# A 1024-token two-layer block on eight cores: six blocks of the first output projection in three passes over halves

## Chip, cores and metric

The kernel runs on the 8 cores of one Trainium2 chip. Every core runs the same program on its own 128 tokens and on the tokens before them that it needs; no core waits for another. The metric is the device time of the slowest core, in microseconds (us), the median of several runs.

## The reference, cut to what matters

```python
# first block
mixed = jnp.concatenate([y_pool, y_sb, y_mem], axis=-1)      # 1024 features
x = x + jnp.einsum('bse,ed->bsd', mixed, w_out[l])           # the first output projection
# second block, layer 0
h = rmsnorm_2(x, ln_g)
b_gate, c_gate, u, z = jnp.split(h @ w_in, 4, axis=-1)
v = c_gate * u
conv = ...                                                   # causal, width 3, one filter per channel
x = x + (b_gate * conv * jax.nn.silu(z)) @ w_out
# second block, layer 1: windowed attention with sinks, gate, output projection
```

`y_pool` is a pooling mixer, `y_sb` a stick-breaking attention of 8 heads, `y_mem` an attention over a memory of 256 tokens; each is multiplied by a gate. All of it is fp32.

## The kernel before

Features lie on the partitions, tokens on the free axis. A weight matrix is cut into blocks of 128 output features; a block is one tile of 128 x 1024 fp32 (512 KB), that is 8 chunks `k` of 128x128. There are 104 blocks in one array. `W` = 258 is the number of columns of a core in the first part: its 128 tokens, 128 before them and two more for the convolution.

Two ways of multiplying a block are used. Most blocks go through `project` (L1702 to L1704): weights and inputs are each split in a high half (rounded to the format fp32r) and a low half (what the rounding lost, also fp32r), and each chunk takes three matmuls, high x high, high x low, low x high. ScalarE makes the high half of a block (`copy_hi`, L635), and then GpSimd the low half (`weight_lo`, L487, in place over the weights that came in). Other blocks, `PLAIN`, are multiplied as they are in fp32. The first output projection (`out1`, L1931) is of this kind before the change: 8 blocks (`B_OUT1` + 0 to 7, numbers 28 to 35) of 8 matmuls each, from the mixed features in `ybuf` (8 chunks x 258). The profile counts each plain fp32 matmul as two.

The order of work around it is written out by hand for each engine:

- TensorE ends the attention (unit 15 of the loop over `UNITS`), then does chunks 0 to 3 of `MIX_ORDER` of block 0, the second pooling product (`pool_mix(1)`), the same chunks of blocks 1, 2 and 3, then the other half of blocks 0 to 3, then blocks 4 to 7. Then comes the convolution layer: 32 blocks (36 to 67) through `project`, of which the first reads its inputs chunk by chunk as they are made (`h1_lo`), and the eight blocks of the second output projection.
- ScalarE, after the attention: `output_low(7)`, `gate_act(7)` (L695), a table load, and then for each block `c` of `out1`: copy the sum scaled (`xl`, L940), copy it plain (`xs`, L941), square that of the block before (L934), and, for `c` = 2 to 5, `copy_hi` of blocks 36 to 39.
- VectorE: the last attention sums, `memory_out(4)` and `(5)`, `pool_out(0)` and `(1)` (L1252), which finish the last chunks of `ybuf`; then for each block `c` of `out1`: add the residual (L1496), wait for ScalarE's two copies, form the low half of the scaled input (L1498, which raises `h1_lo`), and add up the squares of the block before (L1489).
- GpSimd: `gate(7)`, `attention_gate(3)`, then `weight_lo` for blocks 36 to 75 in order.
- SyncE issues the weight transfers in order (L375). The blocks from 28 on lie in six slots, the slots 2, 3, 0, 1, 4, 5 in turn; a block's transfer waits until TensorE is done with the block that had its slot before. Blocks 34 and 35 follow `out1` blocks 0 and 1, blocks 36 and 37 follow blocks 2 and 3, blocks 38 and 39 follow blocks 4 and 5.

The eight results of `out1` lie in the eight PSUM banks; blocks 0 to 3 use the banks that the attention leaves last (scores, turned weights, values), so TensorE waits for `product`, `a_split` and `y_done` before them.

Of the kernel before, what the change touches and what calls it, by code (L numbers as in the profile page):

```python
# [5 lines left out]
F32 = mybir.dt.float32  # L6
F32R = mybir.dt.float32r
U32 = mybir.dt.uint32
ACT = mybir.ActivationFunctionType
ALU = mybir.AluOpType  # L10
# [6 lines left out]
KC = D // P  # L17
# [5 lines left out]
W = BAND + CONV_HALO  # L23
# [5 lines left out]
PAIRS = 4  # L29
# [11 lines left out]
B_K, B_Q, B_V = (0, 7, 12, 17), (1, 8, 13, 18), (2, 10, 15, 20)  # L41
B_MEM = 3
# [5 lines left out]
B_OUT1 = 28  # L48
B_CONV = 36
# [10 lines left out]
SPLIT = B_K2  # L60
# [23 lines left out]
for _n, _b in enumerate(IN_ORDER):  # L84
# [2 lines left out]
    SLOT_LAST[_b] = _same[-1] if _same else None  # L87


PLAIN = B_V + tuple(range(B_MEM, B_MEM + 4)) + tuple(range(B_OUT1, B_OUT1 + KC))  # L90
HALVES_TURN = [sum(SLOT[_a] == SLOT[_b] and _a not in PLAIN for _a in IN_ORDER[:IN_ORDER.index(_b) + 1])
               for _b in range(len(SLOT))]

# [50 lines left out]
    0, 8, 16, 24, 32, 40, 64, 66, 67, 68, 69, 70, 86, 88)  # L144

X_H1_HI, X_H1_LO, X_Y = 0, W, 2 * W
MIX_ORDER = (2, 3, 4, 6, 7, 0, 5, 1)
GATE_ORDER = (2, 3, 4, 6, 7, 5, 0, 1)
GATE_USE = ("sg0", "sg1", "sg2", "mg0", "mg1", "sg3", "pg0", "pg1")
# [43 lines left out]
def build(nc, xT, memT, wall, poolw, consts, vecs, gainq, cnt, win, rope, ropeq, out):  # L193
    ctx = ExitStack()
    with ctx:
        ctx.enter_context(nc.sbuf_tensor("arena", [P, 53120], F32))

        def at(name, kb, shape, dt):
            return nc.alloc_sbuf_tensor_at(name, [P] + shape, dt, offset=BASE + int(kb * KB))


        xh, xl = at("xh", 0, [KC, S], F32R), at("xl", 32, [KC, S], F32R)
# [40 lines left out]
        ybuf = at("ybuf", 186.75, [KC, W], F32)  # L243
# [63 lines left out]
        def sig(name):  # L307
            if name not in sems:
                sems[name] = ctx.enter_context(nc.semaphore(name))
            return sems[name]  # L310
# [20 lines left out]
        def ready(eng, use):  # L331

            eng.wait_ge(sig(f"bank_ready{BANK[use]}"), TURN[use])
# [5 lines left out]
        def bank(use, cols=slice(0, HALF), rows=slice(None)):  # L339
            return ps[rows, BANK[use], cols]  # L340
# [22 lines left out]
        def emptied(eng, use):  # L363

            eng.wait_ge(sig(f"bank_free{BANK[use]}"), TURN[use])
# [115 lines left out]
        def _(pool):  # L481
            link = chain_of(pool, "pool_chain")

            def weight_lo(b):
                s = SLOT[b]
                pool.wait_ge(sig(f"w_hi{s}"), HALVES_TURN[b])
                pool.tensor_tensor(wlo[s][:, :, :], wraw[s][:, :, :], whf[s][:, :, :],  # L487
                                   ALU.subtract).then_inc(sig(f"w_lo{s}"), 1)
# [21 lines left out]
            def attention_gate(p):  # L510
                pool.wait_ge(sig("y_done"), 2 * p + 2)
                gated(2 + p)
                pool.tensor_tensor(ybuf[:, 2 + p, CONV_HALO:], ybuf[:, 2 + p, CONV_HALO:], ysb[p % 3][:, CONV_HALO:],
                                   ALU.mult).then_inc(sig("y_mixed"), 1)
# [107 lines left out]
                    gate(6)  # L622
            gate(7)
            attention_gate(3)
            for b in range(B_CONV, SPLIT):
                weight_lo(b)
            for g in range(4):
                sink_scale(g)
# [2 lines left out]
        def _(sc):  # L631
            link = chain_of(sc, "act_chain")

            def copy_hi(b):
                weight_hi(sc, lambda o, i: sc.activation(o, i, ACT.Copy), b)  # L635
# [54 lines left out]
            def gate_act(n):  # L690

                use = GATE_USE[n]
                emptied(sc, use)
                wait(sc, "gate_done", n - 1)
                sc.activation(gate_buffer[n % 2][:, :], ybuf[:, GATE_ORDER[n], :], ACT.Sigmoid)\  # L695
                    .then_inc(sig("gate_act"), 1)
# [229 lines left out]
            output_low(UNITS // 2 - 1)  # L926
            gate_act(7)


            def square(c):  # L930

                sc.wait_ge(sig("h1_lo"), c + 1)
                x1 = bank(f"o{c}", slice(0, W))
                sc.activation(x1, x1, ACT.Square).then_inc(sig("sq1_ready"), 1)  # L934

            sc.preload_act_table_set("natural_log_exp_and_others")
            for c in range(KC):
                x1 = bank(f"o{c}", slice(0, W))
                sc.wait_ge(sig("x1_done"), c + 1)
                sc.activation(xl[:, c, X_H1_HI:X_H1_HI + W], x1, ACT.Copy, scale=vec[:, V_GA + c:V_GA + c + 1])  # L940
                sc.activation(xs[:, c, :], x1, ACT.Copy).then_inc(sig("x1_kept"), 1)  # L941
                if c:
                    square(c - 1)
                if KC <= c + LATE < KC + 4:
                    copy_hi(B_OUT1 + c + LATE)
            square(KC - 1)
# [141 lines left out]
        def _(ve):  # L1088
# [159 lines left out]
            def pool_out(c):  # L1248

                ready(ve, f"pm{c}")  # L1250
                ve.wait_ge(sig("gate_done"), GATE_ORDER.index(c) + 1)
                ins = ve.scalar_tensor_tensor(ybuf[:, c, :], bank(f"pm{c}", slice(0, W)), vec[:, V_PS + c:V_PS + c + 1],  # L1252
                                              ybuf[:, c, :], ALU.mult, ALU.mult)
                freed(ins, f"pm{c}")
# [223 lines left out]
            pool_out(0)  # L1478
            pool_out(1)

            ve.wait_ge(sig("xs_in"), 16)
            def square_sum(c):
                ve.wait_ge(sig("sq1_ready"), c + 1)
                square = bank(f"o{c}", slice(0, W))
                if c == 0:
                    ins = ve.tensor_copy(ssx[:, :], square)
                else:
                    is_in(f"o{c - 1}")
                    ins = ve.tensor_tensor(ssx[:, :], ssx[:, :], square, ALU.add)  # L1489
                freed(ins, f"o{c}")  # L1490
# [189 lines left out]
        def _(pe):  # L1680
            def open_bank(use):

                if TURN[use] > 1:
                    pe.wait_ge(sig(f"bank_free{BANK[use]}"), TURN[use] - 1)

            def filled(ins, use):
                ins.then_inc(sig(f"bank_ready{BANK[use]}"), 1)

            def project(b, use, hi, lo, first=0, last=KC, chunks=None, order=range(KC)):


                s = SLOT[b]
                for n in range(first, last):
                    k = order[n]
                    if n == 0:
                        pe.wait_ge(sig(f"w_lo{s}"), HALVES_TURN[b])
                        open_bank(use)
                    if chunks:
                        pe.wait_ge(sig(chunks[0]), chunks[1] + n + 1)
                    a, z = hi(k), lo(k)  # L1700
                    dst = bank(use, slice(0, a.shape[1]))
                    pe.matmul(dst, whi[s][:, k, :], a, start=(n == 0), stop=False)  # L1702
                    pe.matmul(dst, whi[s][:, k, :], z, start=False, stop=False)  # L1703
                    ins = pe.matmul(dst, wlo[s][:, k, :], a, start=False, stop=(n == KC - 1))  # L1704
                    if n == KC - 1:
                        filled(ins, use)
# [206 lines left out]
            def parts(t, hi, lo, width):  # L1913
                return (lambda k: t[:, k, hi:hi + width]), (lambda k: t[:, k, lo:lo + width])

            def out1(c, first=0, last=KC):
                b, use = B_OUT1 + c, f"o{c}"
                s = SLOT[b]
                for n in range(first, last):
                    k = MIX_ORDER[n]  # L1920
                    if n == 0:
                        pe.wait_ge(sig(f"w_in{s}"), 16 * SLOT_TURN[b])
                        open_bank(use)
                    if c == 0:
                        if k < 2:
                            emptied(pe, f"pm{k}")
                        elif k < 2 + PAIRS:
                            pe.wait_ge(sig("y_mixed"), k - 1)
                        else:
                            pe.wait_ge(sig("m_mixed"), k - 5)  # L1930
                    ins = pe.matmul(bank(use, slice(0, W)), wraw[s][:, k, :], ybuf[:, k, :], start=(n == 0),  # L1931
                                    stop=(n == KC - 1))
                if last == KC:
                    filled(ins, use)
# [186 lines left out]
            early = 4  # L2121
            pe.wait_ge(sig("halo_mixed"), 1)
            pe.wait_ge(sig("product"), 2 * UNITS)
            out1(0, 0, early)
            pool_mix(1)
            out1(1, 0, early)
            pe.wait_ge(sig("a_split"), 2 * UNITS)
            out1(2, 0, early)
            pe.wait_ge(sig("y_done"), 2 * PAIRS)
            out1(3, 0, early)  # L2130
            for c in range(4):
                out1(c, early, KC)
            for c in range(4, KC):
                out1(c)

            for c in range(KC):
                for m in range(4):
                    off = CONV_HALO * (m // 2)
                    b, use = B_CONV + 4 * c + m, f"c{c}{m}"
                    project(b, use, *parts(xl, X_H1_HI + off, X_H1_LO + off, W - off),  # L2140
                            chunks=("h1_lo", 0) if c == 0 and m == 0 else None)
# [3 lines left out]
            for c in range(KC):  # L2145
                project(B_OUT2 + c, f"p{c}", lambda k: xh[:, k, X_Y:X_Y + BAND], lambda k: xl[:, k, X_Y:X_Y + BAND],
                        chunks=("cy_lo", 0) if c == 0 else None)
# [236 lines left out]
```

## Time and profile before

| | us |
|---|---|
| median of 3 runs | 469.18 |
| lowest and highest | 468.65 and 470.41 |
| the profiled execution | 470.51 |
| its span, core 0, the slowest | 468.7 |
| spans of the other cores | 465.6 to 467.8 |
| busy in the span: TensorE | 453.4 (97%) |
| ScalarE, VectorE, GpSimd | 220.5, 212.2, 182.6 |

The profile shows one execution. A row of the timeline gives the start and the duration of an instruction, or of several alike in a row (x2), its engine and line, what it writes and reads, and in brackets the idle time before it with what ended that. PE is TensorE, DVE VectorE, ACT ScalarE, POOL GpSimd, SP SyncE. Matmuls overlap, so their cost is read from the distance of their starts. In the chain of work that ended last each piece counts once, so its durations add up.

### The profile page before, as it was taken

Reading aid. Unit: us, or ns where it says so; the run is one execution under the profiler, and the core shown is the slowest. Engines: PE = TensorE matmul, PEld = TensorE weight load, DVE = VectorE, ACT = ScalarE, POOL = GpSimd, SP = SyncE. Lnnn points to the kernel's source line nnn. Section 1 sums busy time; section 2 is a strip of 40 time slices with the busy share of each in tenths; the row PEclk is TensorE's granted clock in tenths of the full one; section 3 lists DMA queues with packets and bytes.
Section 4 is the critical chain, followed back from the end, with each engine's and each line's share of the span. In section 5 each row is a group of like instructions: output and inputs, shape, how many; then the busy total and the mean of one; then the engine's idle time right before and its main releaser. Section 6 shows DMA issues by size and latency. Waiting matters only on the chain.

```text
span 468.7 us, 7177 instructions; the slowest of 8 cores (465.6 to 468.7 us)
## 1 busy us (share of the span) xinstructions
PE 453.4 (97%) x2806; PEld 393.3 (84%) x2806; DVE 212.2 (45%) x397; ACT 220.5 (47%) x396; POOL 182.6 (39%) x114
## 2 busy tenths in 40 slices
PE   3799999999999999999999999999999999999997
PEld 2588878877788779778898899999999998788785
DVE  2588354435455467566643344333333221525322
ACT  4673563633425644887322555444444742335600
POOL 0004023303323205587710539988888820011300
PEclk9899999999999999999999999999999999999999
DMA  7990444132013023212743545555555599961001
GB/s 139 236 297 16 134 152 164 50 131 91 0 53 129 0 91 97 92 47 37 233 134 93 197 162 180 180 184 185 186 184 181 184 301 347 349 225 52 1 0 47
DMA packets 22602, 65.13 MB, mean 139 GB/s; under 512 B 3244, under 2 KB 7468, under 8 KB 22568
## 3 DMA queue, kind: packets, MB, share of 16 engines
q1 hardware_dynamic: 22568, 64.67, 43.2%
q8 instruction: 23, 0.38, 0.3%
q14 instruction: 11, 0.09, 0.1%
HBM read 62.04 MB, written 0.52 MB: 133 GB/s over the span
## 4 chain that ended last, share of the span: by engine, by line
PE 91%; DVE 3%; DMA 2%; issue 1%; ACT 1%; SPq 1%; DVEq 0%
PE ps L1702 15%; PE ps L1703 14%; PE ps L1704 14%; PE ps L2170 9%; PE ps L2072 9%; PE ps L1931 6%; PE ps L1730 3%; PE ps L1909 3%; PE ps L1760 3%; PE ps L1746 3%; DMA xin<-in_x 2%; PE ps L2155 1%; PE ps L2239 1%; PE ps L1714 1%; PE ps L1781 1%
## 5 line engine op out<-in xcount | busy, mean ns | idle before, releaser
L487 POOL TENSOR_TENSOR weights_a<-weights_in_a,weights_a 128x1024 fp32r<-128x1024 f32 x44 | 105.1, 2403 | 117.3 <-ACT weights_a L635 117.1
L1703 PE MATMUL ps<-xl,weights_a 128*128 128x258 f32 (+3 forms) x376 | 111.6, 297 | 0.0
L1703 PEld LDWEIGHTS ps<-xl,weights_a 128*128 128x128 f32 x376 | 71.1, 189 | 1.5
L1702 PE MATMUL ps<-xh,weights_a 128*128 128x258 f32 (+3 forms) x200 | 64.2, 321 | 0.0
L1704 PE MATMUL ps<-xh,weights_a 128*128 128x258 f32 (+3 forms) x200 | 61.8, 309 | 0.0
L635 ACT ACTIVATE weights_a<-weights_in_a 128x1024 fp32r<-128x1024 f32 x44 | 46.1, 1054 | 30.8 <-DMA weights_in_a<-in_w 30.8
L1702 PE MATMUL ps<-xl,weights_a 128*128 128x258 f32 (+1 forms) x176 | 50.0, 284 | 0.0
L1704 PE MATMUL ps<-xl,weights_a 128*128 128x258 f32 (+1 forms) x176 | 49.5, 281 | 0.0
L1134 DVE TENSOR_TENSOR split_a<-ps,split_a 128x512 fp32r<-128x512 f32 (+1 forms) x32 | 21.0, 656 | 56.2 <-ACT split_a L654 56.2
L2072 PE MATMUL ps<-weights_a,xh 128*128 128x512 f32 x128 | 35.5, 407 | 10.2 <-ACT weights_a L766 7.4
L1702 PEld LDWEIGHTS ps<-xh,weights_a 128*128 128x128 f32 x200 | 37.6, 188 | 7.1 <-issue 5.6
L1704 PEld LDWEIGHTS ps<-xh,weights_a 128*128 128x128 f32 x200 | 37.6, 188 | 2.1
L2072 PEld LDWEIGHTS ps<-weights_a,xh 128*128 128x128 f32 x128 | 25.0, 197 | 15.9 <-ACT weights_a L766 7.3
L654 ACT ACTIVATE split_a<-ps 128x512 fp32r<-128x512 f32 (+1 forms) x32 | 18.3, 572 | 37.8 <-PE ps L1746 37.5
L487 POOL TENSOR_TENSOR weights_b<-weights_in_b,weights_b 128x1024 fp32r<-128x1024 f32 x14 | 33.6, 2407 | 6.0 <-ACT weights_b L635 6.0
L1704 PEld LDWEIGHTS ps<-xl,weights_a 128*128 128x128 f32 x176 | 33.6, 191 | 0.0
L1702 PEld LDWEIGHTS ps<-xl,weights_a 128*128 128x128 f32 x176 | 33.2, 189 | 0.0
L1703 PE MATMUL ps<-xl,weights_b 128*128 128x256 f32 (+1 forms) x112 | 31.5, 282 | 0.0
L558 POOL TENSOR_TENSOR st<-st,sm 128x1024 f32<-128x1024 f32 x4 | 7.6, 1896 | 57.3 <-DVE sm L1635 57.3
L1702 PE MATMUL ps<-xl,weights_b 128*128 128x256 f32 (+1 forms) x80 | 22.8, 285 | 0.0
L635 ACT ACTIVATE weights_b<-weights_in_b 128x1024 fp32r<-128x1024 f32 x14 | 14.8, 1059 | 16.4 <-DMA weights_in_b<-in_w 16.4
L1704 PE MATMUL ps<-xl,weights_b 128*128 128x256 f32 (+1 forms) x80 | 22.5, 281 | 0.0
(275 smaller groups left out, 940.9 us busy)
## 6 DMA issues: line engine op xcount, KB each, us to landing
weights_in_a<-in_w SPq DMA_DIRECT2D x70, 512.0 KB, 4.5
weights_in_b<-in_w SPq DMA_DIRECT2D x20, 512.0 KB, 4.6
weights_in_c<-in_w SPq DMA_DIRECT2D x8, 512.0 KB, 10.1
xin<-in_x SPq DMA_DIRECT2D x7, 512.0 KB, 11.3
vback<-vtok SPq DMA_DIRECT2D x4, 448.0 KB, 3.5
weights_in_a<-in_w SPq DMA_DIRECT2D x12, 128.0 KB, 9.0
xs<-in_x SPq DMA_DIRECT2D x1, 1032.0 KB, 10.3
weights_in_e<-in_w SPq DMA_DIRECT2D x2, 512.0 KB, 12.5
```

Source lines behind the costliest of these rows:

```text
L487: pool.tensor_tensor(wlo[s][:, :, :], wraw[s][:, :, :], whf[s][:, :, :], ALU.subtract).then_inc(sig(f"w_lo{s}"), 1)
L635: weight_hi(sc, lambda o, i: sc.activation(o, i, ACT.Copy), b)
L654: sc.activation(split_a[h][:, c0 // P:, 0, :], ps[:, TURN_BANK, c0:].rearrange("p (b q) -> p b q", q=P), ACT.Copy).then_inc(sig("a_hi"), 1)
L1134: ve.tensor_tensor(split_a[h][:, c0 // P:, 1, :], ps[:, TURN_BANK, c0:].rearrange("p (b q) -> p b q", q=P), split_a[h].bitcast(F32)[:, c0 ...
L1702: pe.matmul(dst, whi[s][:, k, :], a, start=(n == 0), stop=False)
L1703: pe.matmul(dst, whi[s][:, k, :], z, start=False, stop=False)
L1704: ins = pe.matmul(dst, wlo[s][:, k, :], a, start=False, stop=(n == KC - 1))
L1730: ins = pe.matmul(ps[:, Z_BANK + h, c0:], qraw[p % 3][own, own_queries(u)], kraw[p % 3][own, first:first + HALF - c0], start=True, stop=ha ...
L1746: ins = pe.transpose(ps[:, TURN_BANK, c:c + P], mq[:, u % 2, h, c:c + P], ident)
L1931: ins = pe.matmul(bank(use, slice(0, W)), wraw[s][:, k, :], ybuf[:, k, :], start=(n == 0), stop=(n == KC - 1))
L2072: return pe.matmul(bank(use), x[:, k, P * j:P * j + P], values[w][:, :, k, :], start=start, stop=stop)
L2170: ins = pe.matmul(bank(use, slice(0, 2 * P)), tokens[:, k, :], raw[s][:, :, k, :], start=(k == 0 and not adds), stop=(k == KC - 1), skip_g ...
```

## The change

Blocks 2 to 7 of `out1` go through three passes over halves; blocks 0 and 1 stay plain. ScalarE copies the eight chunks of `ybuf` as high halves into `xh` (`mixed_hi`), VectorE forms the low halves beside them (`mixed_lo`). ScalarE now makes the high halves of the weights of blocks 30 to 35, VectorE the low half of block 30, GpSimd those of 31 to 35 ahead of 36. ScalarE's table load comes after this work. On TensorE only blocks 0 and 1 are begun before the last chunks are there; block 2 waits for each low half as it comes.

```diff
-PLAIN = B_V + tuple(range(B_MEM, B_MEM + 4)) + tuple(range(B_OUT1, B_OUT1 + KC))
+
+PLAIN_OUT1 = 2
+PLAIN = B_V + tuple(range(B_MEM, B_MEM + 4)) + tuple(range(B_OUT1, B_OUT1 + PLAIN_OUT1))
...
+X_MIX_HI, X_MIX_LO = 0, W
...
             attention_gate(3)
-            for b in range(B_CONV, SPLIT):
+            for b in range(B_OUT1 + 3, SPLIT):
                 weight_lo(b)
...
             gate_act(7)
 
+            def mixed_hi(n):
+                k = MIX_ORDER[n]
+                if n == 0:
+
+                    ready(sc, "A5")
+                    sc.wait_ge(sig("halo_mixed"), 1)
+                if n == 3:
+
+                    ready(sc, "pm1")
+                if k < 2:
+                    emptied(sc, f"pm{k}")
+                elif k < 2 + PAIRS:
+                    sc.wait_ge(sig("y_mixed"), k - 1)
+                else:
+                    sc.wait_ge(sig("m_mixed"), k - 5)
+                sc.activation(xh[:, k, X_MIX_HI:X_MIX_HI + W], ybuf[:, k, :], ACT.Copy).then_inc(sig("mix_hi"), 1)
+
+            copy_hi(B_OUT1 + 2)
+            for n in range(3):
+                mixed_hi(n)
+            copy_hi(B_OUT1 + 3)
+            for n in range(3, KC):
+                mixed_hi(n)
+            copy_hi(B_OUT1 + 4)
+            copy_hi(B_OUT1 + 5)
...
                 if c:
                     square(c - 1)
+                if c in (1, 2):
+                    copy_hi(B_OUT1 + 5 + c)
                 if KC <= c + LATE < KC + 4:
                     copy_hi(B_OUT1 + c + LATE)
...
             pool_out(1)
 
+            def mixed_lo(n):
+                k = MIX_ORDER[n]
+                ve.wait_ge(sig("mix_hi"), n + 1)
+                ve.tensor_tensor(xh[:, k, X_MIX_LO:X_MIX_LO + W], ybuf[:, k, :],
+                                 xh.bitcast(F32)[:, k, X_MIX_HI:X_MIX_HI + W], ALU.subtract).then_inc(sig("mix_lo"), 1)
+
+            weight_lo(B_OUT1 + 2)
+            for n in range(KC):
+                mixed_lo(n)
             ve.wait_ge(sig("xs_in"), 16)
...
                 b, use = B_OUT1 + c, f"o{c}"
                 s = SLOT[b]
+                if c >= PLAIN_OUT1:
+                    project(b, use, *parts(xh, X_MIX_HI, X_MIX_LO, W), first, last,
+                            chunks=("mix_lo", 0) if c == PLAIN_OUT1 else None, order=MIX_ORDER)
+                    return
...
             out1(1, 0, early)
             pe.wait_ge(sig("a_split"), 2 * UNITS)
-            out1(2, 0, early)
             pe.wait_ge(sig("y_done"), 2 * PAIRS)
-            out1(3, 0, early)
-            for c in range(4):
+            for c in range(2):
                 out1(c, early, KC)
-            for c in range(4, KC):
+            for c in range(2, KC):
                 out1(c)
```

## Rows read from the trace of the kernel before

**Rows 1.** Page, part 4: share of the chain by engine.
```profile
PE 91%; DVE 3%; DMA 2%; issue 1%; ACT 1%; SPq 1%; DVEq 0%
```
**Rows 2.** Chain in order of time around the projection: start, us, what.
```profile
242.85 1.74 PE ps L1931 x8
244.60 0.43 PE ps L1714 x2
245.03 26.12 PE ps L1931 x120
```
**Rows 3.** Timeline of TensorE: 258-column matmuls in three passes, two stretches.
```profile
231.62 0.28 PE L1702 MATMUL ps<-xh,weights_a 128*128 128x258 f32 x1
...
233.66 0.28 PE L1704 MATMUL ps<-xh,weights_a 128*128 128x258 f32 x1
...
270.80 0.47 PE L1702 MATMUL ps<-xl,weights_a 128*128 128x258 f32 x1
271.11 0.28 PE L1703 MATMUL ps<-xl,weights_a 128*128 128x258 f32 x1
...
273.53 0.29 PE L1702 MATMUL ps<-xl,weights_a 128*128 128x258 f32 x1
```
**Rows 4.** Timeline of VectorE, 243 to 273 us.
```profile
245.56 0.88 DVE L1252 SCALAR_TENSOR_TENSOR ybuf<-ps,vec,ybuf 128x258 f32<-128x258 f32 x2 [0.24 <-DVE ybuf L1284]
...
271.29 0.43 DVE L1496 TENSOR_TENSOR ps<-ps,xs 128x258 f32<-128x258 f32 x1
...
272.54 0.49 DVE L1498 SCALAR_TENSOR_TENSOR xl<-ps,vec,xl 128x258 fp32r<-128x258 f32 x1 [0.82 <-ACT xs L941]
```
**Rows 5.** Timeline of ScalarE, 243 to 269 us.
```profile
243.18 0.41 ACT L695 ACTIVATE gate<-ybuf 128x258 f32<-128x258 f32 x1
243.60 1.28 ACT L936 ACT_TABLE_LOAD   x1
...
268.82 1.06 ACT L635 ACTIVATE weights_b<-weights_in_b 128x1024 fp32r<-128x1024 f32 x1 [2.43 <-DMA weights_in_b<-in_w]
```
**Rows 6.** Timeline of GpSimd: the first weight halves after the attention.
```profile
261.59 4.68 POOL L487 TENSOR_TENSOR weights_a<-weights_in_a,weights_a 128x1024 fp32r<-128x1024 f32 x2 [16.54 <-ACT weights_a L635]
```
**Rows 7.** Timeline of the SyncE queue: two weight issues.
```profile
238.91 0.33 SPq L375 DMA_DIRECT2D weights_in_a<-in_w  x1
...
264.21 0.33 SPq L375 DMA_DIRECT2D weights_in_b<-in_w  x1
```
**Rows 8.** Tile weights_in_b, 240 to 275 us: issue to landing.
```profile
DMA to landing us min/median/max: 3.3/3.3/4.6
```
**Rows 9.** Groups by line and shape: count, busy, mean ns, idle before.
```profile
L1294 DVE TENSOR_TENSOR weights_a<-weights_in_a,weights_a 128x1024 fp32r<-128x1024 f32 x3 | 3.7, 1221 | 0.5 <-ACT weights_a L761 0.5
```
**Rows 10.** Line L1507, both inputs in SBUF: duration ns min/median/max.
```profile
L1507 DVE TENSOR_TENSOR ur<-rbc x1: 428/428/428, 278.4 to 278.4; 128x258 f32<-128x258 f32 x1
```
**Rows 11.** Core 0, timeline of VectorE beside GpSimd's weight halves.
```profile
37.76 1.22 DVE L1312 TENSOR_TENSOR acc<-acc,xsq 128x1024 f32<-128x1024 f32 x1
39.01 2.31 DVE L1340 CAST later<-cst 128x128 fp32r<-128x128 f32 x1
41.24 2.44 DVE L1341 CAST behind<-cst 128x128 fp32r<-128x128 f32 x1
```
**Rows 12.** Core 0, L487 on the same stretch: ns min/median/max, first and last start.
```profile
L487 POOL TENSOR_TENSOR weights_e<-weights_in_e,weights_e x2: 2393/2735/3077, 38.2 to 41.2; 128x1024 fp32r<-128x1024 f32 x2
```
**Rows 13.** Core 1, timeline of VectorE beside GpSimd's weight halves.
```profile
36.26 2.37 DVE L1342 TENSOR_TENSOR h_sel<-cst 32x16 f32<-32x16 f32 x1
38.56 0.21 DVE L1343 TENSOR_SCALAR behind<-cst 128x128 fp32r<-128x128 f32 x1
...
38.83 0.21 DVE L1345 TENSOR_SCALAR hkey<-cst 128x128 fp32r<-128x128 f32 x1
39.07 2.33 DVE L1348 CAST hkey<-cst 128x8 fp32r<-128x8 f32 x2
```
**Rows 14.** Core 1, L487 on the same stretch.
```profile
L487 POOL TENSOR_TENSOR weights_e<-weights_in_e,weights_e x2: 2441/2586/2732, 36.2 to 38.6; 128x1024 fp32r<-128x1024 f32 x2
```

## The prediction, made before the changed kernel ran

> **What bounds the kernel now.** I read the chain of work that ended last first: TensorE is 91% of it [rows 1]. Around the change it is unbroken TensorE work: 8 entries of L1931 in 1.74 us, the pooling product in 0.43, then 120 entries in 26.12 us up to 271.15 [rows 2]. An entry is half a plain matmul, so one plain chunk costs 2 x 26.12 / 120 = 0.435 us and a block of eight 3.48 us. The reader should then look at the other engines in this stretch. They are mostly idle, but each matters at its two ends: VectorE finishes the mixed features at 245.56 + 0.88 = 246.44 [rows 4], GpSimd does nothing for 16.54 us before 261.59 [rows 6], and behind the projection the convolution reads its inputs as ScalarE and VectorE make them. Behind 271.15 TensorE goes on without a gap, and the later weight transfers wait for TensorE's own progress, so what is won or lost at the start of the convolution should reach the end whole.
>
> **The passes on TensorE.** Removed: 6 x 8 plain chunks, 48 x 0.435 = 20.9 us. Added: 6 x 24 matmuls. A 258-column matmul of the three passes starts every (233.66 - 231.62) / 17 = 0.120 us over 18 of them in one stretch and every (273.53 - 271.11) / 20 = 0.121 over 21 in the other [rows 3]; I take 0.120, 2.88 us a block, 17.3 us in all. The difference is 3.6 us, with bounds of 3.4 and 3.8 for a spacing of 0.1215 and 0.1188 (the spread over such stretches, an estimate from these rows). The change of kind costs 0.31 instead of 0.12 us once [rows 3]; it happens once before and once after, only earlier, so zero. Plain work now ends after blocks 0 and 1: 245.03 + 12 x 0.435 = 250.25. Undisturbed, the projection would end at 250.25 + 17.3 = 267.55 instead of 271.15.
>
> **The cover at its start.** Before, four half blocks (with the pooling product 7.4 us) stood between 242.85 and the first use of a late chunk; now two do, and that use comes at 242.85 + 1.74 + 0.43 + 1.74 = 246.76. The last chunk (k = 1) is used three chunks later, at 248.1, and is there at 246.44 [rows 4]; the order of work that makes it is untouched. Cost zero, and 1.6 us of slack left; a later `pool_out` would cost what exceeds that.
>
> **ScalarE's new work.** From 243.6, where the table load stood [rows 5], it has in order: `copy_hi(30)`, 1.05 us (the duration of L635 in [rows 5]); three `mixed_hi`, each at most the 0.41 us of an activation of this shape from SBUF [rows 5], so about 0.35 a step; `copy_hi(31)`, ending near 246.6; five more `mixed_hi` to 248.2; `copy_hi` of 32 and 33 to 250.2; and the table load, 1.28, to 251.5. The transfer for 31 was issued at 238.91 [rows 7] and is long in. Queued behind are the two copies of block 0's sum. Its sum is ready at 248.5, so the loop over `c` starts 3 us late; nobody needs it then, since all eight results have banks of their own.
>
> **VectorE's new work.** `weight_lo(30)`: 1.22 us as L1294 has for the same shape [rows 9]. Eight `mixed_lo`: 0.43 us as L1507 with both inputs in SBUF [rows 10], some 0.35 apart since neighbours overlap. From 246.4: low weights at 247.6, low inputs from 248.0 to 250.4. TensorE needs the first at 250.4 and the others every 0.36 us. Hidden, by some 2.4 us, if VectorE runs through.
>
> **GpSimd's new work.** Five more halves at 2.4 us (the undisturbed one in [rows 12]), in front of block 36. If VectorE keeps GpSimd out until 250.4 (below), they end at 252.7, 255.1, 257.5, 260.0, 262.4. TensorE needs block 31 at 253.1 and then one every 2.88 us. The first has 0.4 us of slack, each later one more; 36 ends at 264.8, is needed at 267.55. Zero, with this thin place at block 31.
>
> **The end of the loop over c.** Here a wait appears that the trace of before doesn't have. ScalarE's order makes `c` = 6 wait for `copy_hi(39)`, whose transfer is issued only when block 5 is done. Before, that issue was at 264.21, the copy began at 268.82 (4.6 us later [rows 5, 7]), and the last low half was done at 272.54 + 0.49 = 273.03 [rows 4], 4.2 us after the copy's start; the chunk was used at 273.53 [rows 3], 0.5 in hand. After: block 5 ends at 250.25 + 4 x 2.88 = 261.8, issue 261.85, copy at 266.45, last low half at 270.65. TensorE wants it 7 x 0.363 = 2.5 us after 267.55, at 270.1. Wait: 0.55 us. Transfers of this tile landed 3.3 to 4.6 us after issue [rows 8]; with 3.3 the copies follow block 7 itself (1.74 us from the add at 271.29 to 273.03 [rows 4]), which is 269.4: no wait. With 5 us the wait is 0.95. I take 0.55, as the same transfer has it. The `copy_hi` of 34 and 35 that come in at `c` = 1 and 2 fall in idle time ahead of transfers; zero, since the later copies wait for transfers anyway.
>
> **Sum.** 3.6 - 0.55 = 3.05 us. The profiled execution would go from 470.51 (span 468.7 and 1.8 around it) to 467.5. It lies 1.3 above the median of 469.18, and all cores run the same program; from the median: **466.1 us**. Own range of this case: (3.8 - 0) to (3.4 - 0.95), with the spread of the runs shown (469.18 - 468.65 = 0.5) added: 465.0 to 467.2.
>
> **Rival 1, on the other side: GpSimd and VectorE shut each other out.** The trace shows that they do. On core 0 a cast of 128x128 took 2.31 us and the next 2.44 [rows 11], against about 0.2 us for such a tile on core 1 [rows 13], while GpSimd made two halves; the first of these took 3.08 us instead of 2.39 [rows 12], since an add of VectorE with both inputs in SBUF was running when it began. On core 1 an add of 32x16, both inputs in SBUF, took 2.37 us [rows 13]. `weight_lo(30)` and all `mixed_lo` have both inputs in SBUF, and GpSimd's half of 31 comes up at 246.7. The first turn is VectorE's (246.4). What follows decides: may VectorE's next instruction pass a waiting GpSimd? On core 0 and six other cores GpSimd's second half, begun at 41.2, got in between two casts that stood back to back [rows 11, 12]. On core 1 it didn't: begun at 38.6, it took 2.73 us, 0.33 more than usual, while three short VectorE instructions ran through back to back, and got in only at the gap before 39.07 [rows 13, 14]. If GpSimd gets in at each chance, its three ready halves (31, 32, 33) go between `weight_lo(30)` and `mixed_lo(2)`: 247.6 + 3 x 2.25 + 8 x 0.35 = 257.15 for the last low input, instead of 252.8, when TensorE wants it. Cost 4.4 us against the forecast: 466.1 + 4.4 = **470.5 us**, 1.3 above before. One half that gets in costs nothing (it uses up the 2.4 us of slack), the second costs 2.1: 468.2. The other side is reached at the third.
>
> The Trainium skill (SBUF — State Buffer, Who interferes with whom) says that a VectorE instruction with two SBUF inputs and a GpSimd instruction that reads SBUF take one shared port in turn, each for its whole length, in the order of issue. By that rule GpSimd's half, issued at 246.7, goes before the `mixed_lo` issued at 247.5, and the case above is what it gives: 470.5. The long casts agree with it; core 1's three instructions speak against its strict reading.
>
> I give the running through the better chance: VectorE's instructions here overlap with no gap, as on core 1, and GpSimd comes up in the middle of them, while on the seven cores it came up just as one half ended.
>
> **Rival 2: the gain is lost at the convolution's start.** If transfers take 5 us or more under the closer spacing of issues (2.88 instead of 3.48 us), the waits for 36 to 39 add up on ScalarE and the last low half comes 1.5 to 2.5 us late: 467.5 to 468.5. For it: ScalarE waited for these transfers before [rows 5]. Against: 512 KB in 2.88 us is what the convolution itself draws.
>
> **Rival 3: it doesn't save what it says.** If the passes from `xh` ran no faster than plain (0.145 us apart) the time would be 469 to 470. The same shape from the same tile runs at 0.120 [rows 3]; nearly excluded.
>
> **Chances.** Forecast 0.58, rival 1 in full 0.24 and with two halves 0.07, rival 2 0.08, rival 3 and others 0.03. Faster by over 0.5% (2.3 us, about what a measurement of this kernel tells from none) is most of the forecast's case: 0.51. Within 0.5%: 0.41, with rival 1 in it. Slower by more needs rival 1 and another loss: 0.08. To leave out no more than 0.2, the range has to take in rival 1: 465.0 to 470.7.
>
> **What would show it.** Right: the starts of L1703 in the projection 0.12 us apart; `mixed_lo` 0.35 apart and done before 251; GpSimd's first half recorded as longer than 2.4 us, about 6; the projection's end 3.6 us earlier; one TensorE wait of about half a microsecond just ahead of the last chunk of block 36, and `copy_hi(39)` 4.6 us behind its issue. Wrong by rival 1: single `mixed_lo` of 2.5 us and TensorE idle in block 2. Wrong by rival 2: the idle time at the first convolution block above 1 us. Wrong altogether: a wait for the low weights at the start of blocks 3 to 7.

## The result: slower by 0.7%, and the profile after

| | before | after |
|---|---|---|
| median | 469.03 us (468.37 to 470.41, 6 runs beside those of after) | 472.81 us of 6 runs; 472.65 (471.96 to 472.95) of the 4 that the ratio uses |
| profiled run, its span | 470.51, 468.7 | 472.63, 470.8 |
| first plain matmul of the projection to first convolution matmul | 28.11 | 31.61 on the profiled core, 30.76 to 31.61 on the eight |

The ratio is 1.0071, with a 95% interval of 1.0055 to 1.0087. (Executions in which one die or both ran at a lower clock for long stretches are left out of every ratio here; they are two of after, and all those of `hold_late` and `hold_again` below.) The forecast was 466.1, so it is 6.7 us short, or 6.55 by the four executions. Here and below, a **stage** is the stretch of the table's last row, read from TensorE's timeline on each core: with the change TensorE does less in it, and it takes 3.5 us longer. It begins, before, with this line, and the first convolution matmul is the one at 270.80 [rows 3].

```profile
242.69 1.90 PE L1931 MATMUL ps<-ybuf,weights_in_a 128*128 128x258 f32 x8
```

Behind it little differs: from the second convolution matmul to the end of the span it was 468.7 - 271.11 = 197.6 us before, and 470.8 - 273.48 = 197.3 after.

The page after: the span, the busy times, the shares of the chain by engine (before: [rows 1]) and one group of matmuls, with its idle time and releaser last.

```profile
span 470.8 us, 7304 instructions; the slowest of 8 cores (468.5 to 470.8 us)
...
PE 452.9 (96%) x2854; PEld 394.7 (84%) x2854; DVE 222.4 (47%) x406; ACT 228.5 (49%) x410; POOL 195.1 (41%) x119
...
PE 87%; DVE 5%; DMA 2%; issue 2%; SPq 1%; ACT 1%; DVEq 0%
...
L1741 PE MATMUL ps<-xh,weights_a 128*128 128x258 f32 (+3 forms) x232 | 74.6, 322 | 3.7 <-DVE xh L1514 3.7
```

TensorE's share of the chain fell from 91% to 87%, VectorE's rose from 3% to 5%, and the last line says where: TensorE stood for 3.7 us until `mixed_lo` (L1514) was done. That group has no such wait in the forecast. TensorE's timeline shows it (start, us, instructions; the bracket is the idle time before and what ended it):

```profile
241.75 1.90 PE L1974 MATMUL ps<-ybuf,weights_in_a 128*128 128x258 f32 x8
...
249.29 0.36 PE L1741 MATMUL ps<-xh,weights_a 128*128 128x258 f32 x1
...
251.69 0.39 PE L1741 MATMUL ps<-xh,weights_a 128*128 128x258 f32 x1 [1.81 <-DVE xh L1514]
...
254.19 0.58 PE L1741 MATMUL ps<-xh,weights_a 128*128 128x258 f32 x1 [1.86 <-DVE xh L1514]
254.57 0.42 PE L1742 MATMUL ps<-xh,weights_a 128*128 128x258 f32 x1
254.78 0.42 PE L1743 MATMUL ps<-xh,weights_a 128*128 128x258 f32 x1
...
259.51 0.29 PE L1741 MATMUL ps<-xh,weights_a 128*128 128x258 f32 x1
259.63 0.28 PE L1742 MATMUL ps<-xh,weights_a 128*128 128x258 f32 x1
...
273.36 0.28 PE L1741 MATMUL ps<-xl,weights_a 128*128 128x258 f32 x1
```

Block 2 begins 7.54 us behind the first plain matmul. The forecast had 250.25 - 242.85 = 7.40, and `hold_all` below, where nothing comes late, 7.21: the first low input is already some 0.3 us late, though no wait is recorded for it. Then only the first chunk's low inputs are there; chunks 1 and 2 of block 2 each wait 1.8 us. Behind the second wait there is something that no case of the prediction had: the matmuls start 0.215 us apart (254.57, 254.78) and not 0.12 (259.51, 259.63). What the other two engines did, first VectorE:

```profile
245.41 1.22 DVE L1124 TENSOR_TENSOR weights_a<-weights_in_a,weights_a 128x1024 fp32r<-128x1024 f32 x1
246.55 9.27 DVE L1514 TENSOR_TENSOR xh<-ybuf,xh 128x258 fp32r<-128x258 f32 x8
...
L1514 DVE TENSOR_TENSOR xh<-ybuf,xh x8: 414/416/2600, 246.5 to 255.4; 128x258 fp32r<-128x258 f32 x8
...
  PE ps L1741: 3.7, 2
```

then GpSimd, whose first half came directly behind its wait for ScalarE's copy:

```profile
245.53 3.33 POOL L490 TENSOR_TENSOR weights_a<-weights_in_a,weights_a 128x1024 fp32r<-128x1024 f32 x1 [1.42 <-ACT weights_a L638]
248.82 5.02 POOL L490 TENSOR_TENSOR weights_b<-weights_in_b,weights_b 128x1024 fp32r<-128x1024 f32 x2
259.91 9.49 POOL L490 TENSOR_TENSOR weights_a<-weights_in_a,weights_a 128x1024 fp32r<-128x1024 f32 x4 [6.07 <-ACT weights_a L638]
```

The eight `mixed_lo` take 9.27 us, where eight back to back take about 2.8. Their median is 416 ns; three take up to 2600. GpSimd has three halves in the same stretch, and the long instructions of the two engines end in turn: `weights_a` of VectorE ends at 246.63, the half that was issued at 245.53 (3.33 us, 0.9 more than the usual 2.4) at 248.86, the first `mixed_lo` shortly behind that, and so on. The windows of the stretch show what followed (busy us of PE, PEld, DVE, ACT, POOL, then PE's granted clock and the DMA share):

```profile
241.70:249.00 7.30, 7.30 (x36) 6.30 (x35) 6.26 (x11) 7.03 (x15) 4.74 (x4) 1.00 0.29 88
249.00:254.20 5.20, 1.53 (x9) 0.86 (x7) 5.20 (x4) 1.19 (x1) 4.84 (x2) 0.85 0.62 182
254.20:259.40 5.20, 5.20 (x24) 5.20 (x25) 3.56 (x11) 2.31 (x6) 0.00 (x0) 0.50 0.00 0
...
core 1: 468.8 us, clock 0.996
core 2: 470.8 us, clock 0.993
```

Between 249.0 and 254.2 TensorE was busy for 1.53 of 5.20 us; from 254.2 its granted clock was 0.50, the lower level (1.2 GHz), and 24 matmuls took what 43 take at 0.121. It stayed so until 259.4. The 0.85 of the window before says that the clock fell inside the second wait already, at about 252.7, 1 us behind the end of the first. The last two lines are from the list of cores: the mean clock is 0.992 or 0.993 on five cores, with 6.8 us at the lower level counted from the recorded clock, and 0.996 on three, with 3.4. On all five the clock fell behind the first wait and before the end of the second (0.1 to 1.0 us behind the first wait's end), on the three only behind the second. Core 4 shows it: the matmuls directly behind its first wait are 0.21 us apart (its timeline, and a window in front of its second wait).

```profile
250.04 0.54 PE L1741 MATMUL ps<-xh,weights_a 128*128 128x258 f32 x1 [1.80 <-DVE xh L1514]
250.38 0.42 PE L1742 MATMUL ps<-xh,weights_a 128*128 128x258 f32 x1
250.59 0.42 PE L1743 MATMUL ps<-xh,weights_a 128*128 128x258 f32 x1
252.53 0.58 PE L1741 MATMUL ps<-xh,weights_a 128*128 128x258 f32 x1 [1.51 <-DVE xh L1514]
...
250.10:252.50 2.40, 0.91 (x3) 0.61 (x3) 2.40 (x2) 0.00 (x0) 2.09 (x1) 0.50 0.44 179
```

### The profile page after: what moved, and what is told of

It reads as the page before. It is cut to its first block, busy times and chain, and to the rows that moved or that the text cites. A ratio compares the mean times of both kernels' runs of the same rounds, so it can differ in the third digit from the quotient of the medians.

```text
span 470.8 us, 7304 instructions; the slowest of 8 cores (468.5 to 470.8 us)
## 1 busy us (share of the span) xinstructions
PE 452.9 (96%) x2854; PEld 394.7 (84%) x2854; DVE 222.4 (47%) x406; ACT 228.5 (49%) x410; POOL 195.1 (41%) x119
## 4 chain that ended last, share of the span: by engine, by line
PE 87%; DVE 5%; DMA 2%; issue 2%; SPq 1%; ACT 1%; DVEq 0%
PE ps L1741 16%; PE ps L1742 15%; PE ps L1743 15%; PE ps L2211 9%; PE ps L2115 8%; PE ps L1769 3%; PE ps L1948 3%; PE ps L1799 3%; PE ps L1785 3%; DMA xin<-in_x 2%; PE ps L2196 1%; PE ps L2280 1%; PE ps L1753 1%; DVE xh L1514 1%; PE ps L1820 1%
## 5 line engine op out<-in xcount | busy, mean ns | idle before, releaser
L490 POOL TENSOR_TENSOR weights_a<-weights_in_a,weights_a 128x1024 fp32r<-128x1024 f32 x47 | 112.9, 2418 | 108.7 <-ACT weights_a L638 108.4
L1741 PE MATMUL ps<-xh,weights_a 128*128 128x258 f32 (+3 forms) x232 | 74.6, 322 | 3.7 <-DVE xh L1514 3.7
L1743 PE MATMUL ps<-xh,weights_a 128*128 128x258 f32 (+3 forms) x232 | 71.9, 310 | 0.0
L638 ACT ACTIVATE weights_a<-weights_in_a 128x1024 fp32r<-128x1024 f32 x48 | 50.3, 1055 | 23.0 <-DMA weights_in_a<-in_w 23.0
L1741 PEld LDWEIGHTS ps<-xh,weights_a 128*128 128x128 f32 x232 | 44.9, 194 | 11.5 <-issue 6.0
L1743 PEld LDWEIGHTS ps<-xh,weights_a 128*128 128x128 f32 x232 | 44.8, 193 | 2.1
L490 POOL TENSOR_TENSOR weights_b<-weights_in_b,weights_b 128x1024 fp32r<-128x1024 f32 x16 | 38.5, 2421 | 4.3 <-ACT weights_b L638 4.2
L1742 PE MATMUL ps<-xl,weights_b 128*128 128x256 f32 (+1 forms) x112 | 31.6, 282 | 0.0
L638 ACT ACTIVATE weights_b<-weights_in_b 128x1024 fp32r<-128x1024 f32 x16 | 16.8, 1055 | 10.9 <-DMA weights_in_b<-in_w 10.9
```

## The experiments

Three questions: is it GpSimd that makes the low halves late; how much of the loss is the lateness and how much the clock; and does the forecast's sum hold once the collision is gone? My theory from here: **the two engines shut each other out over VectorE's second SBUF input, three halves get in, that is 4.4 us, and the idle time that it causes on TensorE lowers the clock, which is the other 2.3.** The rival: the low halves come late for another reason (what they read, ScalarE's new order), and the clock falls by itself with the change of kind.

**1. GpSimd held until all low inputs are there (`hold_all`).** Nothing else is touched; the weight halves of blocks 3 and on start later.

```diff
             for b in range(B_OUT1 + 3, SPLIT):
+                if b == B_OUT1 + 3:
+                    pool.wait_ge(sig("mix_lo"), KC)
                 weight_lo(b)
```

> GpSimd waits until all eight low inputs are made before it starts the low half of block 31. Theory T (VectorE and GpSimd shut each other out, and TensorE's clock falls after the idle time that follows): every L1514 takes 0.42 us, all done 2.9 us after the low half of block 30, TensorE never waits in block 2, granted clock 1.00 throughout, 465.4 to 466.4 us, that is 6.4 to 7.4 below the changed kernel. Rival S (the low inputs are slow by themselves, or the high halves come late): nothing changes for TensorE, 472.8 us, or more because GpSimd is later.

Measured: 465.92 us (465.46 to 466.46) beside 468.98 of before; ratio 0.9934 (0.9916 to 0.9951). The stage is 24.89 us on every core, 6.7 less than on the profiled core of after, and the clock 1.000. Profiled core (4): the line of `mixed_lo`, then VectorE's, GpSimd's and TensorE's timelines.

```profile
L1516 DVE TENSOR_TENSOR xh<-ybuf,xh x8: 418/419/421, 245.6 to 248.0; 128x258 fp32r<-128x258 f32 x8
...
245.62 2.78 DVE L1516 TENSOR_TENSOR xh<-ybuf,xh 128x258 fp32r<-128x258 f32 x8
...
248.48 2.40 POOL L490 TENSOR_TENSOR weights_a<-weights_in_a,weights_a 128x1024 fp32r<-128x1024 f32 x1 [5.30 <-DVE xh L1516]
250.84 4.78 POOL L490 TENSOR_TENSOR weights_b<-weights_in_b,weights_b 128x1024 fp32r<-128x1024 f32 x2
...
240.83 1.90 PE L1976 MATMUL ps<-ybuf,weights_in_a 128*128 128x258 f32 x8
...
248.04 0.47 PE L1743 MATMUL ps<-xh,weights_a 128*128 128x258 f32 x1
```

No long `mixed_lo` is left, none above 421 ns, and TensorE has no wait in blocks 2 to 7 although GpSimd begins 7.65 us behind the first plain matmul and not 3.78. The one wait near the stage stands behind it, ahead of the last chunk of the first convolution block, on three of the eight cores (0.58, 0.42 and 0.25 us), as on core 2. Below it is called the end wait.

```profile
267.31 0.39 PE L1743 MATMUL ps<-xl,weights_a 128*128 128x258 f32 x1 [0.58 <-DVE xl L1539]
```

This is what was expected. So the collision is the whole loss: one wait on GpSimd turns 0.7% slower into 0.7% faster.

**2 and 3. How many halves are free? (`hold_after_one`, `hold_after_two`).** The same line with `b == B_OUT1 + 4` lets one half in, with `B_OUT1 + 5` two.

> GpSimd may make the low half of block 31 at once and waits only ahead of block 32. Theory T: one L1514 of 2.6 us, the rest 0.42; the slack of 2.4 us takes it up, so no TensorE wait and the same time as with GpSimd held back from the start, 465.4 to 466.5. Rival S: 472.8.

> GpSimd makes the halves of 31 and 32 and waits ahead of 33. Theory T: two L1514 of 2.6 us, one TensorE wait of 1.8 us, in all about 2.1 us above hold_all. If it takes the two waits together to lower TensorE's clock: 467.5 to 468.3 with the clock at 1.00. If one wait does it: 2.3 more, 469.8 to 470.6, with a stretch at 0.5. Rival S: 472.8.

Measured: with one half in, 465.59 us (464.68 to 465.75), ratio 0.9923 (0.9902 to 0.9944), stage 25.10, no wait recorded inside the projection. With two, 469.43, ratio 1.0003 (0.9989 to 1.0016), which lies between the two cases expected. Every core then shows a single wait of 1.8 us in the projection, but they fall into two groups: stage 27.17 on cores 0, 1, 5 and 7, and 28.64 on 2, 3, 4 and 6. Two cores side by side, the line of `mixed_lo` and TensorE's wait on core 6, then the window from 252 to 256 of core 6 and of core 0:

```profile
L1516 DVE TENSOR_TENSOR xh<-ybuf,xh x8: 412/414/2595, 246.9 to 253.6; 128x258 fp32r<-128x258 f32 x8
...
252.05 0.39 PE L1743 MATMUL ps<-xh,weights_a 128*128 128x258 f32 x1 [1.81 <-DVE xh L1516]
...
252.00:256.00 4.00, 3.95 (x20) 3.95 (x21) 3.18 (x9) 0.75 (x2) 1.90 (x1) 0.57 0.29 104
...
252.00:256.00 4.00, 4.00 (x36) 4.00 (x35) 2.36 (x7) 2.59 (x6) 2.40 (x1) 1.00 0.38 131
```

The same wait left one core at a granted clock of 0.57 with 20 matmuls in 4 us, and the other at 1.00 with 36. (Core 0's wait ended at 250.17, and no lower clock is recorded in the whole stage of it.) The lateness costs 27.17 - 24.89 = 2.3 us with two halves, the clock 1.5 more where it falls. Half by half the lateness is 0.2, 2.3 and (below) 4.4 us: the first takes the slack that the forecast counted and 0.2 more, each later one costs a whole half of GpSimd less the one chunk of 0.36 us that TensorE does in between.

**4. TensorE kept busy through the waits (`fill`).** Four plain matmuls into the unused bank `o3` are put ahead of chunk 1 and of chunk 2 of block 2; the low halves come as late as before.

```diff
+                    if use == "o2" and n in (1, 2):
+                        for _ in range(4):
+                            pe.matmul(bank("o3", slice(0, W)), ident, ybuf[:, 2, :], start=True, stop=True)
                     if chunks:
                         pe.wait_ge(sig(chunks[0]), chunks[1] + n + 1)
```

> The changed kernel with four plain matmuls of no use (1.74 us) put into each of TensorE's two waits in block 2; all other engines as they are. Theory T: the eight low inputs are as late as before, but the granted clock stays at 1.00, the matmuls of block 2 and 3 are 0.12 apart instead of 0.215, and the 2.3 us that the clock cost come back: 470.2 to 470.9 us. If the clock falls for another reason (the dense passes, say): 472.8 with the same stretch at 0.5.

Measured: 469.91 us, 0.3 below the range expected, ratio 1.0025 (1.0011 to 1.0040), stage 29.3 on every core. The line of `mixed_lo` and the window from 247 to 259 of fill, and then the same window of after:

```profile
L1514 DVE TENSOR_TENSOR xh<-ybuf,xh x8: 415/416/2591, 245.5 to 254.4; 128x258 fp32r<-128x258 f32 x8
...
247.00:259.00 12.00, 11.79 (x76) 10.18 (x76) 10.15 (x14) 5.06 (x9) 5.93 (x4) 1.00 0.40 131
```

```profile
247.00:259.00 12.00, 8.33 (x39) 7.34 (x38) 10.36 (x12) 5.08 (x9) 6.84 (x3) 0.74 0.31 87
```

VectorE's and GpSimd's work is drawn out exactly as after, but the clock stays at 1.00, and the 2.3 us between 31.6 and 29.3 are gone. What is left, 29.3 - 24.9 = 4.4 us, is the lateness alone. The clock thus falls with TensorE's idle time, not with the change of kind, and the 6.7 us of the profiled core's stage, which are also the size of the miss, split into 4.4 and 2.3.

**5. The second input from PSUM (`psum_operand`).** GpSimd is not held. Only where `mixed_lo` reads its second input changes.

```diff
                 ve.tensor_tensor(xh[:, k, X_MIX_LO:X_MIX_LO + W], ybuf[:, k, :],
-                                 xh.bitcast(F32)[:, k, X_MIX_HI:X_MIX_HI + W], ALU.subtract)...
+                                 bank("o7", slice(0, W)), ALU.subtract).then_inc(sig("mix_lo"), 1)
```

> The changed kernel, but each low input is formed against an idle PSUM bank instead of the high half in xh, so L1514 has one input in SBUF (the low halves, and so the output, are not the reference's). GpSimd's three halves run beside it as in the change. Theory T (it is the second SBUF input that lets GpSimd shut VectorE out): L1514 takes 0.42 us each, GpSimd 2.4 us each apart from the first, which still meets the low half of block 30; no TensorE wait, clock 1.00, 465.2 to 466.5 us. Rival: any VectorE work on these tiles beside GpSimd is slow (the destination, or SBUF as a whole): L1514 still 2.6 us, 472.8.

Measured: 467.22 us (466.15 to 468.37) beside 469.94; ratio 0.9945 (0.9924 to 0.9966). That is above the range expected, but the kernel before was 1.0 us slower beside it than beside `hold_all`, whose ratio was 0.9934. The stage is 24.89 on every core, with end waits of about 0.3 us behind it on three, clock 1.000 on all. The profiled core (1), `mixed_lo` and GpSimd's timeline:

```profile
L1514 DVE TENSOR_TENSOR xh<-ybuf,ps x8: 415/416/417, 246.3 to 248.7; 128x258 fp32r<-128x258 f32 x8
...
245.33 3.34 POOL L490 TENSOR_TENSOR weights_a<-weights_in_a,weights_a 128x1024 fp32r<-128x1024 f32 x1 [1.42 <-ACT weights_a L638]
248.63 4.74 POOL L490 TENSOR_TENSOR weights_b<-weights_in_b,weights_b 128x1024 fp32r<-128x1024 f32 x2
```

GpSimd's half runs from 245.33 to 248.67 and the eight `mixed_lo` from 246.3 to 249.1, across its end and the next one's start: neither notices the other, and the two halves behind run at 2.4 us. The first is still 3.34, since VectorE's weight half, with both inputs in SBUF, was running when it began. So it isn't how long either engine works, nor ScalarE's order: it is the second input in SBUF. (Such a bank holds nothing useful, so the low halves and with them the output are wrong: this is a proof and no version to keep.)

**6. Four plain blocks (`plain4`).** If two is bad because the low halves come too early, four give the engines time: `PLAIN_OUT1 = 4`, all four begun early as before, GpSimd's loop from block 5 of the projection, one `weight_lo` on VectorE (block 4).

```diff
-PLAIN_OUT1 = 2
+PLAIN_OUT1 = 4
...
-            for b in range(B_OUT1 + 3, SPLIT):
+            for b in range(B_OUT1 + 5, SPLIT):
                 weight_lo(b)
...
-            weight_lo(B_OUT1 + 2)
+            weight_lo(B_OUT1 + 4)
```

> Blocks 0 to 3 plain and begun early as before the change, only 4 to 7 in three passes; the side work is there but 3.5 us smaller for two more blocks (GpSimd has one half, of block 33, beside the low inputs), no hold. Theory T: one L1514 of 2.6 us, the cover on TensorE is 7 us longer, no wait, clock 1.00: gain 4 x 0.6 = 2.4 us, 466.2 to 467.2. If the three passes are themselves worth less than 0.6 us a block, or cost something later: 468 to 469.

Measured: 468.50 us beside 469.94; ratio 0.9970 (0.9957 to 0.9983). The stage is 26.03, with an end wait behind it on every core, 0.32 to 1.18 us. It was expected faster, at 466.2 to 467.2, and came out in the other case's 468 to 469: of the 28.11 - 26.03 = 2.08 us that the stage gains in matmuls, the end wait takes 0.32 to 1.18 back. From the profiled core (4), VectorE's timeline and TensorE's:

```profile
247.74 4.94 DVE L1510 TENSOR_TENSOR xh<-ybuf,xh 128x258 fp32r<-128x258 f32 x8
```

```profile
272.16 0.39 PE L1737 MATMUL ps<-xl,weights_a 128*128 128x258 f32 x1 [0.50 <-DVE xl L1533]
```

The eight low inputs still take 4.94 us: one half of GpSimd gets in and costs nothing, as the plain blocks are the slack. A version that never holds GpSimd is faster than before, too, but by less.

**7. One plain block (`best`).** The other way on: `PLAIN_OUT1 = 1`, blocks 1 and 2 of the projection split during the last attention unit, where ScalarE and GpSimd were thought to have room, and GpSimd held as in experiment 1.

```diff
-PLAIN_OUT1 = 2
+PLAIN_OUT1 = 1
...
+                    weight_lo(B_OUT1 + 1)
                     gate(6)
+                    weight_lo(B_OUT1 + 2)
...
+            pool.wait_ge(sig("mix_lo"), KC)
             for b in range(B_OUT1 + 3, SPLIT):
```

> Seven blocks in three passes (only block 0 plain), the weight halves of blocks 29 and 30 made ahead, in idle time of ScalarE and GpSimd during the last attention unit, and GpSimd held until the low inputs are made. Theory T: no L1514 above 0.5 us, clock 1.00; block 1 costs 2.9 instead of 3.5 us, but TensorE waits some 0.3 us for the last pooling product in block 0: 0 to 0.5 us below hold_all, 465.3 to 466.2. Rival (the dense passes bring their own loss on the clock or on ScalarE's loop): as slow as hold_all or slower, 466 to 467.

Measured: 467.47 us (465.65 to 469.47) beside 469.94; ratio 0.9949 (0.9933 to 0.9965), no better than `hold_all`. The stage is 25.23 on every core, with one wait in it, which is for the last of the memory features (L1323, the end of `memory_out`) and not, as expected, for the last pooling product:

```profile
245.19 2.13 PE L1977 MATMUL ps<-ybuf,weights_in_a 128*128 128x258 f32 x8 [0.52 <-DVEq L1323]
```

It is also above both ranges expected. With one block the cover at the projection's start is too short. The seventh three-pass block gives (28.11 - 24.89) / 6 = 0.54 us, and yet the stage is 25.23 - 24.89 = 0.34 longer: the short cover costs 0.9 us, of which 0.52 are recorded as a wait. This is the cost that the prediction put at zero for two blocks, and it shows where that zero ends.

**8. The end wait (`hold_late2`, beside `hold_again2`).** `hold_again2` is `hold_all` once more; `hold_late2` adds that the last weight copy of ScalarE stands behind the last `square`, so that no copy waiting for a transfer stands before it.

```diff
-                if KC <= c + LATE < KC + 4:
+                if KC <= c + LATE < KC + 3:
                     copy_hi(B_OUT1 + c + LATE)
             square(KC - 1)
+            copy_hi(B_OUT1 + KC + 3)
```

> The same as hold_late, on another chip or hour: no TensorE wait ahead of the last chunk of block 36 on any core, 0 to 0.5 us below hold_again2 in the same call, 3 to 4 us below the kernel before.

> hold_all once more beside hold_late2: 2.5 to 3.5 us below the kernel before, the wait on some cores.

Measured: ratio 0.9939 (0.9915 to 0.9962) for `hold_late2` and 0.9944 (0.9926 to 0.9962) for `hold_again2`. Neither profile has an end wait. The traces say more than that. First core 2 of `hold_all`, which waited 0.58 us: ScalarE's last weight copy, SyncE's last two issues, and how long their transfers took to land; then the last of these lines for core 2 of `hold_late2`:

```profile
263.05 1.06 ACT L640 ACTIVATE weights_b<-weights_in_b 128x1024 fp32r<-128x1024 f32 x1 [0.86 <-DMA weights_in_b<-in_w]
...
255.46 3.24 SPq L378 DMA_DIRECT2D weights_in_b<-in_w  x2
...
DMA to landing us min/median/max: 4.7/4.7/4.7
```

```profile
DMA to landing us min/median/max: 4.8/4.9/5.0
```

The last copy of `hold_all`'s core 2 began 263.05 - 258.4 = 4.7 us behind its issue. Read so on every core, the wait goes with this distance: 4.68, 4.51 and 4.35 us on the three cores of `hold_all` that wait (0.58, 0.42 and 0.25 us), 3.3 to 3.6 on the other five. In all runs here with two or fewer plain blocks and without the move, each core at 4.27 us or more waits and none at 4.18 or less. In `hold_again2` the largest is 4.05, so it had nothing to wait for. In `hold_late2` the transfers of core 2 took 4.8 to 5.0 us, longer than on any core that waited in `hold_all`, and there is no wait: the move does remove it. The same pair had run before as `hold_late` and `hold_again`, on another chip. No time of theirs can be compared, but six cores of each have a mean clock of 0.999 or 1.000: two of the six wait in `hold_again` (0.53 and 0.26 us), none in `hold_late`, where one had transfers of 4.5 us. The gain is too small to show in the ratios. What is settled is that `hold_all` repeats.

## Why the prediction was wrong

**Where it failed.** The step is VectorE's new work: "Hidden, by some 2.4 us, if VectorE runs through", with the choice below rival 1, "I give the running through the better chance". VectorE did not run through. Rival 1 happened in full, which had a chance of 0.24, and the outcome, slower by over 0.5%, had 0.08. Rival 1's price was right: three halves in, 4.4 us, and 4.4 measured (`fill` against `hold_all`). Its last low input was put at 257.15 - 242.69 = 14.5 us behind the first plain matmul, and it came at 255.8 - 241.75 = 14.1. The Trainium skill (SBUF — State Buffer, Who interferes with whom) was the rule that I weighed and set against core 1; it is borne out by `mixed_lo` of 2600 ns beside a GpSimd half, and by `psum_operand`, where the same instruction takes 416.

**Why I chose wrongly.** I let one observation decide: three short instructions of core 1 that ran through a waiting GpSimd [rows 13, 14]. They are TENSOR_SCALAR with one input, as the long casts of core 0 are, so neither could say what instructions with two inputs do. The only evidence on instructions with both inputs in SBUF on core 1 was the add of 32x16 that took 2.37 us [rows 13], which spoke for the rival. Seven cores showed the engines taking turns [rows 11, 12]. I explained them away by "comes up in the middle", without a row for it. After, GpSimd came up 0.12 us behind the start of a VectorE instruction (245.53 against 245.41), in the middle, and got the next turn. Why the three short ones ran through stays open: one input alone doesn't explain it, as casts with one input were shut out on core 0 [rows 11], and no run tried it.

**What no case had.** TensorE's idle time was priced at its own length. It cost 1.9 to 2.3 us more on the five cores with 6.8 us at the lower clock (stages of 31.19 to 31.61 against 29.3), and 1.5 on those with 3.4 (30.77 - 29.3). This is why the time lies above even the range's upper end of 470.7, which was rival 1's 470.5: 24.9 + 4.4 = 29.3 us would have been 470.5, and 31.6 is 472.8.

**Point by point, the rest of the sum.**
- The passes on TensorE: 3.6 us foreseen. `hold_all` recorded 28.11 - 24.89 = 3.2, 3.4 with the 0.19 us which the change of kind takes in the record of before at the first convolution matmul [rows 3]. The spacing was 0.121, the slow end of the bounds. Mechanism right, 0.2 us too much. (By its own terms the prediction's first range begins at 469.18 - 3.8 - 0.5 = 464.9, and not at 465.0.)
- The cover at the start: zero, and no wait there in any run with two plain blocks. `best` shows the price of one.
- ScalarE's new work: its copies and `mixed_hi` ended 5.3 us behind the projection's first matmul (245.36 + 1.64 - 241.75) where 5.5 was foreseen. Right.
- GpSimd: with the hold, three halves from 248.48, and no wait at block 31 or later. The "thin place" held. The sign to look for, a first half of about 6 us, didn't come: it took 3.33 and then kept its turns.
- The end of the loop over `c`: 0.55 us foreseen. Among the runs that hold GpSimd it was 0.18 to 0.58 on two or three of the cores (`hold_all`, `hold_after_one`, `hold_after_two`, `hold_again`), about 0.3 on three in `psum_operand`, and none in `hold_again2`: up to the foreseen size, but not on most cores. The mechanism was right: the wait comes where the last copy begins late behind its issue, and 4.64 and 4.68 us gave 0.53 and 0.58, where the prediction had 4.6 and 0.55. What it took for every core happens on few: the transfers of the others land sooner. No core of after has the wait; its last copies began 3.3 to 4.1 us behind the issue.
- The sum: 3.05 us foreseen for undisturbed engines, and 468.98 - 465.92 = 3.06 measured by `hold_all`. Two errors go against each other in it, 0.2 us too much for the passes and an end wait that most cores don't have; that they meet within 0.01 is luck.
- Rival 2 (the convolution's start): nothing of it after. The end wait is what eats into `plain4`'s gain, 0.32 to 1.18 us.
- Rival 3 (no faster than plain): no; the three passes run 0.121 apart against 0.145.

## What to carry to other kernels

When side work moves to another place, list for each engine what it reads and from where, not only how long it takes: a VectorE instruction with both inputs in SBUF, placed beside long GpSimd instructions, can pay a whole one of theirs each time that one is ready, here 2.6 us for 0.42 of work. Where such work feeds TensorE within a few microseconds, let GpSimd wait for it (here one wait, from +0.7% to -0.7%) or take an input from PSUM. And price stalls of TensorE like these of 1.8 us at more than their length, as the clock behind them can fall.

## What the runs showed that I had not expected

- **A fall of the clock after short waits.** TensorE was idle for 1.81 and 1.86 us within 5.2 us, and the granted clock went from 1.00 to 0.50, with matmuls 0.215 apart for 5 us. It held for 6.8 us by the recorded clock on five cores and 3.4 on three, in the same execution and with the same waits.
- **One wait of 1.8 us can be enough.** In `hold_after_two` four cores fell to the lower level behind it, and four did not. After, five of eight fell before their second wait was over. What tells them apart was not tried.
- **Filling a wait with work of no use gives time back.** Eight plain matmuls in `fill`, put where TensorE had waited, returned 2.3 us.
- **One half costs next to nothing, and may be let in.** `hold_after_one` (0.9923) and `hold_all` (0.9934) can't be told apart. Both beat before and after, and either is the version to keep: the change with GpSimd's loop held for the low inputs.
